# The last down projection goes token tile by token tile, and VectorE finishes the last norm without GpSimd

**Profiler page.** The page is one execution under the profiler, slowest core; times in us unless marked ns, Lnnn a source line. Parts: engine busy times, 40 slices in busy tenths (PEclk is TensorE's granted clock), DMA queues, the critical chain, the costliest instruction groups (busy, mean ns, idle before and its releaser), DMA issues.

```text
span 2186.4 us, 29150 instructions
## 1 busy us (share of the span) xinstructions
PE 2159.7 (99%) x11058; PEld 1836.9 (84%) x11058; DVE 1432.2 (66%) x1480; ACT 1021.9 (47%) x1224; POOL 28.5 (1%) x38
## 2 busy tenths in 40 slices
PE   8999999999999999999999999999999999999997
PEld 7888888888888888888888888888888888888886
DVE  5766666756665666566787666567656665666557
ACT  4445656444444444444645545554444444444443
POOL 2000000000000000000000000000000000000002
PEclk9999999999999999999999999999999999999999
DMA  8554564655555555555564555555655555555552
GB/s 278 174 173 165 177 236 155 231 192 184 188 195 186 186 192 192 192 173 196 169 218 158 187 168 173 176 171 187 225 187 186 195 190 192 174 194 190 192 192 96
DMA packets 203809, 409.05 MB, mean 187 GB/s; under 512 B 6800, under 2 KB 9088, under 8 KB 202736
## 3 DMA queue, kind: packets, MB, share of 16 engines
q1 hardware_dynamic: 201920, 398.94, 54.7%
q0 software_dynamic: 1840, 9.44, 1.3%
HBM read 406.26 MB, written 2.10 MB: 187 GB/s over the span
## 4 chain that ended last, share of the span: by engine, by line
PE 96%; DVE 1%; SPq 1%; DMA 1%; ACT 0%; issue 0%
PE ps L679 30%; PE ps L680 16%; PE ps L695 15%; PE ps L697 15%; PE ps L696 15%; PE ps L683 2%; DMA raw<-in_ev_w_in 1%; PE ps L767 0%; SPq L273 0%; PE ps L735 0%; PE ps L808 0%; SPq L275 0%; PE ps L715 0%; PE ps L713 0%; PE ps L714 0%; PE ps L766 0%
## 5 line engine op out<-in xcount | busy, mean ns | idle before, releaser
L364 ACT ACTIVATE w_hi<-raw 128x1024 fp32r<-128x1024 f32 x752 | 790.3, 1059 | 832.1 <-PE ps L697 479.1
L981 DVE TENSOR_TENSOR w_lo<-raw,w_hi 128x1024 fp32r<-128x1024 f32 x752 | 902.7, 1220 | 358.3 <-ACT w_hi L364 358.0
L679 PE MATMUL ps<-xT,w_hi 128*128 128x512 f32 x2880 | 1034.1, 401 | 4.4 <-DVE xT L1011 3.7
L680 PE MATMUL ps<-xT,w_lo 128*128 128x256 f32 x3072 | 830.5, 281 | 0.0
L679 PEld LDWEIGHTS ps<-xT,w_hi 128*128 128x128 f32 x2880 | 542.1, 188 | 130.4 <-DVE xT L1011 4.7
L680 PEld LDWEIGHTS ps<-xT,w_lo 128*128 128x128 f32 x3072 | 580.7, 189 | 17.1
L695 PE MATMUL ps<-w_hi,yT 128*128 128x512 f32 x1240 | 484.1, 390 | 0.0
L697 PE MATMUL ps<-w_hi,yT 128*128 128x512 f32 x1240 | 482.7, 389 | 0.0
L696 PE MATMUL ps<-w_lo,yT 128*128 128x512 f32 x1240 | 482.4, 389 | 0.0
L1053 DVE TENSOR_TENSOR res<-ps,res 128x1024 f32<-128x1024 f32 x131 | 160.4, 1224 | 187.6 <-PE ps L697 187.6
L697 PEld LDWEIGHTS ps<-w_hi,yT 128*128 128x128 f32 x1240 | 232.8, 188 | 48.8
(11 more groups left out here) (182 smaller groups left out, 897.6 us busy)
## 6 DMA issues: line engine op xcount, KB each, us to landing
raw<-in_mlp_w SPq DMA_DIRECT2D x256, 1024.0 KB, 5.0
raw<-in_od_w_in SPq DMA_DIRECT2D x48, 1024.0 KB, 5.2
raw<-in_ev_w_in SPq DMA_DIRECT2D x36, 1024.0 KB, 5.0
raw<-in_ev_w_out SPq DMA_DIRECT2D x16, 1024.0 KB, 5.0
raw<-in_od_w_out SPq DMA_DIRECT2D x16, 1024.0 KB, 5.0
raw<-in_ev_w_in SPq DMA_DIRECT2D x8, 512.0 KB, 12.9
res<-in_x SPq DMA_DIRECT2D x8, 256.0 KB, 10.5
rg<-in_ln_mix_g POOLq DMA_DIRECT2D x2, 1024.0 KB, 5.2
```

Of the source, the lines that this page charges most:

```text
L364: nc.scalar.activation(flat(w_hi[:, k % NSPL]), flat(raw[:, k % NRAW]), ACT.Copy).then_inc(s_hi, 1)
L679: nc.tensor.matmul(ps[:, f], w_hi[:, k % NSPL, i, cols], both, start=first, stop=False)
L680: ins = nc.tensor.matmul(ps[:, f, S:2 * S], w_lo[:, k % NSPL, i, cols], xT[:, rows, 0], start=False, stop=False)
L981: nc.vector.tensor_tensor(flat(w_lo[:, k % NSPL]), flat(raw[:, k % NRAW]), flat(w_hi[:, k % NSPL]).bitcast(F32), ALU.subtract).then_inc(s_ ...
```

**Old kernel.**

| what | value |
|---|---|
| time, median of 3 runs | 2187.76 us (2187.63 to 2188.05) |
| profiled execution, its own time | 2188.2 us |
| its span | 2186.4 us |
| TensorE busy (matmuls) | 2159.7 us, 99% |
| VectorE busy | 1432.2 us, 66% |
| ScalarE busy | 1021.9 us, 47% |
| GpSimd busy | 28.5 us, 1% |
| granted TensorE clock | 0.998 |
| 48 matmuls, from the one at 2150.72 to the one at 2161.61 | 10.89 us, 0.227 us each |
| last matmul begins | 2172.26 us |
| one add of a 512 group in one token tile, then its statistics | 0.68 + 0.69 us |

**Task.**

```python
def squared_relu_mlp(x, w1, w2):          # w1 (2048, 8192), w2 (8192, 2048)
    h = jax.nn.relu(x @ w1)
    return (h * h) @ w2

for layer in range(DEPTH):                # DEPTH = 2, ALPHA = 4 ** 0.25
    ...                                   # mixer sublayer
    x = layer_norm(ALPHA * x + mix, ln_mix_g[layer], ln_mix_b[layer])
    x = layer_norm(ALPHA * x + squared_relu_mlp(x, mlp_w1[layer], mlp_w2[layer]), ln_mlp_g[layer], ln_mlp_b[layer])
return x
```

**Patch.** The last block's chunks get buffers of their own: chunks 0 to 3 in `xT`, chunks 4 to 7 in the four usual slots. TensorE goes through all eight chunks for token tile 0 and then through all eight for tile 1; groups 2 and 3 use PSUM banks 0 to 3. VectorE adds each group per token tile and interleaves the gain and bias of tile 0 with the adds of tile 1; GpSimd's two passes go to VectorE. ScalarE normalises tile 0 and half of tile 1; the stores are five instead of six.

```diff
-FIN_DVE = ((0, 0, 768), (1, 0, 1024), (1, 1024, 1536))
-FIN_POOL = ((0, 768, 1408), (0, 1408, D), (1, 1536, D))
+FIN_ACT = ((0, 0, 1024), (0, 1024, D), (1, 1024, 1536), (1, 1536, D))
+FIN_DVE = (1, 0, 1024)
+END_BANKS = (4, 6, 0, 2)
...
+        end_hi, end_lo = ([xT[:, at:at + CK].rearrange("p k h s -> p k (h s)") for at in range(first, KT, 2 * CK)]
+                          for first in (0, CK))
+        end_hi += [w_hi[:, k] for k in range(NSPL)]
+        end_lo += [w_lo[:, k] for k in range(NSPL)]
...
-            dve_1, dve_2, dve_3 = ((s_fin_dve, n + 1, *piece) for n, piece in enumerate(FIN_DVE))
-            pool_1, pool_2, pool_3 = ((s_fin_pool, n + 1, *piece) for n, piece in enumerate(FIN_POOL))
-            stores = (dve_1, pool_1, pool_2, dve_2, pool_3, dve_3)
-            for ready, count, tok, a, b in stores:
-                sp.wait_ge(ready, count)
+            stores = (FIN_ACT[0], FIN_ACT[1], FIN_DVE, FIN_ACT[2], FIN_ACT[3])
+            for n, (tok, a, b) in enumerate(stores):
+                sp.wait_ge(s_fin, n + 1)
                 sp.dma_start(ov[:, tok, a:b], res[:, tok, a:b]).then_inc(s_out, 16)
...
-            for n, (tok, a, b) in enumerate(FIN_POOL):
-                cols = res[:, tok, a:b]
-                pool.wait_ge(s_nact, 10 + n)
-                nc.gpsimd.tensor_tensor(cols, cols, gain_bias[:, 0, a:b], ALU.mult).then_inc(s_pool, 1)
-                pool.wait_ge(s_pool, 1 + n)
-                nc.gpsimd.tensor_tensor(cols, cols, gain_bias[:, 1, a:b], ALU.add).then_inc(s_fin_pool, 1)
...
+            def split_hi_end(k):
+                act.wait_ge(s_raw[k // 2], (B_END - 1) * 16)
+                act.wait_ge(s_used, (B_END - 2) * BLK + (k + 1 if k >= NSPL else 0))
+                nc.scalar.activation(flat(end_hi[k]), flat(raw[:, k]), ACT.Copy).then_inc(s_hi, 1)
...
-                normalise(0, [p[1:] for p in FIN_POOL if p[0] == 0] if n == 3 else LN_PIECES[:2])
+                normalise(0, [p[1:] for p in FIN_ACT if p[0] == 0] if n == 3 else LN_PIECES[:2])
                 root(1)
                 if n == 3:
-                    normalise(1, [p[1:] for p in FIN_POOL if p[0] == 1])
+                    normalise(1, [p[1:] for p in FIN_ACT if p[0] == 1])
...
-                        split_hi(blk, k)
+                        if last and n == 2 and k >= 2 * BLK:
+                            split_hi_end(k - 2 * BLK)
+                        else:
+                            split_hi(blk, k)
...
+            def last_block():
+                blk = B_END - 1
+                for tok in range(TOK):
+                    toks = slice(tok * P, tok * P + P)
+                    for k in range(BLK):
+                        nb, half = divmod(k, 2)
+                        if tok == 0:
+                            if nb < 2 and half == 0:
+                                pe.wait_ge(s_added, N_M1 + 4 * (FB - 1) + nb - 1)
+                            if nb == 2 and half == 0:
+                                pe.wait_ge(s_turned, 2 * (T_M1 + FB))
+                            pe.wait_ge(s_lo, blk * BLK + (k + 1))
+                        out = ps[:, END_BANKS[nb] + tok]
+                        for i in range(CK):
+                            x_hi, x_lo = (hT_last[:, CK * half + i, h, toks] for h in range(2))
+                            nc.tensor.matmul(out, x_hi, end_hi[k][:, i], start=(half == 0 and i == 0), stop=False)
+                            nc.tensor.matmul(out, x_hi, end_lo[k][:, i], start=False, stop=False)
+                            ins = nc.tensor.matmul(out, x_lo, end_hi[k][:, i], start=False,
+                                                   stop=(half == 1 and i == CK - 1))
+                        if tok == 1:
+                            ins.then_inc(s_used, 1)
+                        elif half == 1:
                             ins.then_inc(s_tok0, 1)
...
-                down(b0 + 2 * FB - 1, FB - 1, hT_last, whole=3 if n == 0 else 2)
+                if n == 0:
+                    down(b0 + 2 * FB - 1, FB - 1, hT_last, whole=3)
+                else:
+                    pe.wait_ge(s_hlo, 2 * FB)
+                    last_block()
...
+            def split_lo_end(k):
+                dve.wait_ge(s_hi, (B_END - 1) * BLK + (k + 1))
+                nc.vector.tensor_tensor(flat(end_lo[k]), flat(raw[:, k]), flat(end_hi[k]).bitcast(F32),
+                                        ALU.subtract).then_inc(s_lo, 1)
...
-            def add_end(tok, nb, n_bn):
+            def add_end(tok, nb, n_bn, banks=(4, 6, 4, 6)):
                 cols = res[:, tok, nb * CN:nb * CN + CN]
-                own.step(nc.vector.tensor_tensor(cols, ps[:, (4, 6)[nb % 2] + tok], cols, ALU.add))
+                own.step(nc.vector.tensor_tensor(cols, ps[:, banks[nb] + tok], cols, ALU.add))
...
+            def aggregate(tok):
+                nc.vector.bn_aggr(mv[:, tok], stats[:, tok].rearrange("p a b -> p (a b)")).then_inc(s_var, 1)
             def moments(n, tok):
-                nc.vector.bn_aggr(mv[:, tok], stats[:, tok].rearrange("p a b -> p (a b)")).then_inc(s_var, 1)
+                aggregate(tok)
+                inverse_std(n, tok)
+            def inverse_std(n, tok):
                 dve.wait_ge(s_std, 2 * n + tok + 1)
...
-            def gained(tok, a, b):
+            def last_layer_norm():
+                def end(tok, nb):
+                    if tok == 0:
+                        dve.wait_ge(s_tok0, 4 + nb)
+                    else:
+                        dve.wait_ge(s_used, (B_END - 1) * BLK + 2 * (nb + 1))
+                    add_end(tok, nb, 24 + 4 * tok + nb + 1, END_BANKS)
+                def gain_and_bias(n):
+                    tok, a, b = FIN_ACT[n]
+                    cols = res[:, tok, a:b]
+                    dve.wait_ge(s_nact, 10 + n)
+                    own.step(nc.vector.tensor_tensor(cols, cols, gain_bias[:, 0, a:b], ALU.mult))
+                    own.settle(dve)
+                    nc.vector.tensor_tensor(cols, cols, gain_bias[:, 1, a:b], ALU.add).then_inc(s_fin, 1)
+                dve.wait_ge(s_gb, 128)
+                for nb in range(GROUPS):
+                    end(0, nb)
+                moments(3, 0)
+                minus_mean(0)
+                end(1, 0)
+                gain_and_bias(0)
+                end(1, 1)
+                gain_and_bias(1)
+                end(1, 2)
+                end(1, 3)
+                aggregate(1)
+                tok, a, b = FIN_DVE
                 cols = res[:, tok, a:b]
+                dve.wait_ge(s_var, 8)
                 own.step(nc.vector.scalar_tensor_tensor(out=cols, in0=cols, scalar=mv[:, tok, 0:1],
                                                         in1=gain_bias[:, 0, a:b], op0=ALU.subtract, op1=ALU.mult))
-                own.settle(dve)
+                inverse_std(3, 1)
+                minus_mean(1)
                 nc.vector.scalar_tensor_tensor(out=cols, in0=cols, scalar=rstd[:, tok:tok + 1],
-                                               in1=gain_bias[:, 1, a:b], op0=ALU.mult, op1=ALU.add).then_inc(s_fin_dve, 1)
-            def last_layer_norm():
-                dve.wait_ge(s_gb, 128)
-                for nb in (2, 3):
-                    dve.wait_ge(s_tok0, 2 + nb)
-                    add_end(0, nb, 27 + nb)
-                moments(3, 0)
-                minus_mean(0)
-                gained(*FIN_DVE[0])
-                dve.wait_ge(s_used, B_END * BLK - 2)
-                add_end(1, 2, 31)
-                dve.wait_ge(s_used, B_END * BLK)
-                add_end(1, 3, 32)
-                moments(3, 1)
-                minus_mean(1)
-                gained(*FIN_DVE[1])
-                gained(*FIN_DVE[2])
+                                               in1=gain_bias[:, 1, a:b], op0=ALU.mult, op1=ALU.add).then_inc(s_fin, 1)
+                gain_and_bias(2)
+                gain_and_bias(3)
...
                     for k in range(2, 18):
-                        split_lo(blk, k)
+                        if last and n == 2 and k >= 2 * BLK:
+                            split_lo_end(k - 2 * BLK)
+                        else:
+                            split_lo(blk, k)
+                        if last and n == 2 and k == 2 * BLK + 1:
+                            split_lo_end(2)
+                            split_lo_end(3)
                         if k == 4:
...
+                if n == 2:
+                    for k in range(NSPL, BLK):
+                        split_lo_end(k)
+                    last_layer_norm()
+                    return
```

More of the change, by code:

```diff
@@ L243, in build @@
             sem("gated_hi"), sem("gated_lo"))
-        s_fin_dve, s_fin_pool, s_out = sem("final_by_vector"), sem("final_by_gpsimd"), sem("out_stored")
-        s_dve, s_pool = sem("vector_step"), sem("gpsimd_step")
+        s_fin, s_out = sem("final_by_vector"), sem("out_stored")
+        s_dve = sem("vector_step")
         block = ctx.enter_context(nc.Block())
@@ L343, in _ @@
```

(19 more changed lines are left out.)

**After the run.** The kernel needs nearly the same time, 0.14% less.

The changed kernel took 2184.07 us in the median of 20 runs (2182.47 to 2186.12); the kernel before, run beside it, 2187.52 us (20 runs, 2186.41 to 2188.62). The ratio is 0.9986, 95% interval 0.9979 to 0.9992: 0.08 to 0.21% faster. Applied to the 2187.76 us shown before, the ratio gives 2184.7 us; the median itself lies 0.13 us under the lower edge of the predicted range.

The account below looks back on a forecast made before the run. TensorE was taken to bound the kernel up to its last matmul near 2172.6 us, with VectorE's tail and the store behind. Minus 2.7 in the tail plus 0.1 gave 2.6 us less: 2185.2 us, range 2184.2 to 2186.8.

Parts of the forecast that it names:

- No stall on TensorE: Last block's start: VectorE's add ends at 2152.6, wanted at 2153.4; splits of chunks 4 to 7 end near 2157.4; no wait.
- The last aggregation stays where it was: Tail's start: VectorE falls behind by four adds and two gain-and-bias pieces and reaches the aggregation near 2175.2, as before.
- Moving tile 0 forward wins nothing there: Before the last aggregation: VectorE falls behind there, so doing token tile 0 earlier gains no time at that point.
- VectorE's undisturbed pieces: Behind the last aggregation: without GpSimd beside them, VectorE's pieces take 6.0 us with gaps against 8.71.
- The sum: Whole kernel: minus 2.7 plus 0.1, so 2.6 us less, 0.12%.
- without a gap: Tail of the kernel before: VectorE works unbroken from the last aggregation at 2175.09 to its last piece's end at 2183.80.
- The way to a slower kernel: Last block: four late splits, 1.2 us each, come on TensorE's path; plus 4.9 against minus 2.6, 2190.1 us.

**Why the prediction was right on the tail and wrong on the token order.**

The main cause of the measured gain (2187.52 to 2184.07 us, ratio 0.9986) is that GpSimd's passes no longer run beside VectorE's last pieces; both read two SBUF inputs, and each waited for the other. With GpSimd's passes left out of the kernel before, and nothing else changed, the stretch from the last aggregation to VectorE's end fell from 8.71 to 4.95 us. The new token order has to come with it: VectorE now does tile 0's passes itself, and only in this order does it have the time before the tail. With the old order put back, and GpSimd's passes still gone, the kernel took 2187.05 us, ratio 0.9998 (0.9989 to 1.0007).

Half of GpSimd's 3.76 us comes from its passes on token tile 0 (1.88 us, measured by leaving out those alone), and the new order removes this half even where GpSimd keeps them. The other half comes from its passes on tile 1 (1.89 us) and is removed by giving them to VectorE. VectorE then has four passes of 512 columns behind its second 1024 piece instead of two, which adds 1.19 us, and saves 0.44 us because it does its first 1024 piece while ScalarE takes the square root: the second piece starts 1.77 us after the aggregation and not 2.21. So 4.95 plus 1.19 less 0.44 is the 5.70 us of the changed kernel.

- **No stall on TensorE: right.** The prediction had VectorE end the last block's eight low parts and an add near 2157.4; they ended at 2157.39, and the last block took 21.53 us from first to last matmul, before 21.54. That the two ends agree to 0.01 us is luck: counted from the block's first matmul they ended after 6.2 us, where 6.7 was forecast, and the whole trace was 0.48 us late. Of the points that it named, the add was the tightest: it was done at 2152.86, 1.1 us before TensorE began on those banks (2153.92).
- **The last aggregation stays where it was: right.** It expected 0.1 us later; it was 0.04 (2.83 to 2.87 us after the last matmul's start). Why it stays was right too: with tile 0's gain and bias left out, it came 0.92 us earlier, where the rows of before had made me think of about 1.2.
- **"Moving tile 0 forward wins nothing there": true of the aggregation's start, but the order then had no term in the sum, and this is the step that failed.** The prediction credited all of the gain to VectorE's undisturbed pieces and did not ask what doing tile 0's passes on VectorE would cost in the old order. The order gives VectorE some 6 us more between tile 0's statistics and TensorE's end (they are aggregated 8.9 us before the last matmul's start, before 3.0 us), and the new finish spends them. With the old token order put back, the rest of the change gained nothing clear of noise (2187.05 us), and the aggregation came 2.83 us later. With the new order alone, and GpSimd kept, the kernel took 2184.61 us, the same ratio 0.9986 as the whole change; by the traces, one execution each, it has 2.93 of the 3.17 us. Of these, 0.88 come from an earlier aggregation, 1.88 because GpSimd is through with tile 0 before the tail, and 0.17 from the store. So the parts don't add up: order alone 2.93, finish alone 0.31, both 3.17.
- **The sum: mechanism right, 0.6 us too small.** It forecast 2.6 us less; the traces show 3.17 from the last matmul, the medians 3.45 (the interval allows 1.8 to 4.6). Mis-sized were the stretch, 6.0 us against a measured 5.70 (its 1024 pieces took 1.28 and 1.20, not 1.3 and more; the factors took 0.27, not 0.35; and two of its four 512 passes add only 0.61 to the chain), and the store, held at 2.6 us, which took 2.4. One row was misread: in the kernel before, VectorE did not work "without a gap" behind the aggregation but waited 0.36 us for ScalarE's square root. This is the wait that the changed kernel fills.
- **The way to a slower kernel** (late splits queueing behind the add on TensorE's path, 2190.1 us) didn't occur; the splits of chunk 4 were made with more than 2 us to spare.

What remains in the changed kernel is the 0.9 us by which VectorE lags. GpSimd's tile 0 passes cost nothing in their new place: the stretch is 6.83 us with them there, and also 6.83 us in the old order with them left out, and VectorE waits 1.30 us for TensorE ahead of its last add. Whether a smaller share of tile 1 on GpSimd would gain was not tried.

**What to carry to other kernels.**

A part of a change that leaves a milestone where it was can still be what pays for the change: ask what the engine does with the time it was given, and undo each part on its own before sharing out the gain. In these runs work on GpSimd was free where VectorE waited or read PSUM, and expensive in a tail where VectorE's own operations read two SBUF inputs. Here two 512-column passes of GpSimd cost VectorE 1.9 us, while VectorE did the same two passes itself in 1.3 us. So before moving work to VectorE, see whether it can first be moved ahead of the tail where it stands.

**What the runs showed of the hardware.**

- VectorE and GpSimd took turns instruction by instruction where both read two SBUF inputs, and even a very small operation was held: one on a single column took 0.89 us beside a GpSimd pass and 0.16 us without. The reciprocal just ahead of it, with one input, took 0.16 us beside the same pass. GpSimd is held the same way: a 640-column pass took 2.30 us beside the last of VectorE's gain and bias work on tile 0 and 1.56 beside adds that read PSUM. The Trainium skill, "SBUF — State Buffer", section "Who interferes with whom", says that a VectorE instruction with at most one SBUF input does not contend outside the 2-port modes; the reciprocal and the adds (0.68 us beside a GpSimd pass, 0.69 without) agree.
- Where the last engine got faster, the store gave some of it back: from VectorE's end to the end of the span were 2.4 to 2.5 us in the five traces where the last 1 MB of stores became ready over 2.4 to 2.7 us, and 2.9 to 3.0 us in the two where it became ready within 1.5 us. The kernel before, with its last two stores 0.55 us apart, lies between them at 2.6. No run varied the stores alone.
